# Wider weight blocks in fewer slots, and a shorter row ring, in a hybrid encoder layer

### Which function is being tuned?

```python
z = rmsnorm(x) @ w_in                       # 1024 -> 5632 columns
o_a = band attention(q, k, v + cache)       # 8 heads of 64
o_b = gated linear recurrence(f, i, q)      # 4 heads of 128
h = x + (sigmoid(gate_a) * (o_a @ w_branch_a) + sigmoid(gate_b) * (o_b @ w_branch_b)) @ w_out
# PEER: for every row, 8 heads pick 16 of 16384 experts by product keys
q = rmsnorm(h) @ w_query                    # 1024 -> 2048
idx, gate = top 16 of the sums of the two key halves, softmax
hid = gelu(einsum('nd,nhkd->nhk', rmsnorm(h), u_tab[idx]))
y = rmsnorm(h + einsum('nhk,nhkd->nd', gate * hid, v_tab[idx]))
```

### Which lines change?

Weight blocks have 512 columns (2 MB, 16 KB of each partition) and there are two slots for them, 32 KB in place of 24 KB. The row ring has eight slots of 4 KB in place of ten, so that both together take the same 64 KB. A product stays as it was: 128 columns of weights as the stationary operand, or 256 as the moving one; the order of the products stays too. The branch weights stay at half a slot's depth. The number of blocks asked for ahead at a stage's border is the number of slots, and so becomes two.

```diff
@@ -43,8 +43,8 @@
 STAGES = "ABCDEFGHI"
 KV = 6
 CACHE = 2
-NW = 3
-R = 10
+NW = 2
+R = 8
 ND = 8
 ON_PE = frozenset(range(1, TOPK, 2))
 
@@ -163,36 +163,28 @@
             for s in range(nc_ // P):
                 products.append((g, stage, b, "fm", what, c0 // P + s, s, None))
         else:
-            for ti in range(len(GROUPS[g])):
-                products.append((g, stage, b, "tm", what, c0, 0, ti))
+            for s in range(nc_ // 256):
+                for ti in range(len(GROUPS[g])):
+                    products.append((g, stage, b, "tm", what, c0 + 256 * s, s, ti))
 
     for g in range(len(GROUPS)):
-        for c in (0, 256):
-            add(g, "B", "w_in", 8, c, 256, "fm", "q")
-        for c in (512, 768):
-            add(g, "B", "w_in", 8, c, 256, "fm", "k")
-        for c in (1024, 1280):
-            add(g, "B", "w_in", 8, c, 256, "tm", "v")
+        add(g, "B", "w_in", 8, 0, 512, "fm", "q")
+        add(g, "B", "w_in", 8, 512, 512, "fm", "k")
+        add(g, "B", "w_in", 8, 1024, 512, "tm", "v")
+        for i in range(2):
+            add(g, "D", "w_in", 8, 3584 + 512 * i, 512, "fm", "gate")
+            add(g, "D", "w_a", 4, 512 * i, 512, "fm", "branch")
+        add(g, "E", "w_in", 8, 1536, 512, "fm", "f")
+        add(g, "E", "w_in", 8, 2560, 512, "fm", "qb")
+        add(g, "E", "w_in", 8, 2048, 512, "tm", "i")
+        add(g, "E", "w_in", 8, 3072, 512, "tm", "g")
+        for i in range(2):
+            add(g, "G", "w_in", 8, 4608 + 512 * i, 512, "fm", "gate")
+            add(g, "G", "w_b", 4, 512 * i, 512, "fm", "branch")
+        for i in range(2):
+            add(g, "H", "w_out", 8, 512 * i, 512, "tm", "o")
         for i in range(4):
-            add(g, "D", "w_in", 8, 3584 + 256 * i, 256, "fm", "gate")
-            if i % 2:
-                add(g, "D", "w_a", 4, 512 * (i // 2), 512, "fm", "branch")
-        for c in (1536, 1792):
-            add(g, "E", "w_in", 8, c, 256, "fm", "f")
-        for c in (2560, 2816):
-            add(g, "E", "w_in", 8, c, 256, "fm", "qb")
-        for c in (2048, 2304):
-            add(g, "E", "w_in", 8, c, 256, "tm", "i")
-        for c in (3072, 3328):
-            add(g, "E", "w_in", 8, c, 256, "tm", "g")
-        for i in range(4):
-            add(g, "G", "w_in", 8, 4608 + 256 * i, 256, "fm", "gate")
-            if i % 2:
-                add(g, "G", "w_b", 4, 512 * (i // 2), 512, "fm", "branch")
-        for i in range(4):
-            add(g, "H", "w_out", 8, 256 * i, 256, "tm", "o")
-        for i in range(8):
-            add(g, "I", "w_query", 8, 256 * i, 256, "fm", "query")
+            add(g, "I", "w_query", 8, 512 * i, 512, "fm", "query")
     return blocks, products
 
 
@@ -263,7 +255,7 @@
         T1 = T12[:, 0]
         T2 = T12[:, 1]
         skT = T12[:, :, :, :].rearrange("p a b c -> p (a b c)")
-        wring = sb("wring", [P, NW, 2048])
+        wring = sb("wring", [P, NW, 4096])
         bias = sb("bias", [P, 2, WIN])
         S_tile = sb("S_tile", [P, HB, 2, P])
         S_mid = sb("S_mid", [P, HB, P])
@@ -574,7 +566,7 @@
                                        start=(k == 0), stop=(k == nk - 1))
                     else:
                         _, rows, c0 = GROUPS[g][ti]
-                        mm = pe.matmul(PS[0:rows, n % 2, 0:ncol], act_in[:, k, c0:c0 + rows], w[:, k, :],
+                        mm = pe.matmul(PS[0:rows, n % 2, 0:256], act_in[:, k, c0:c0 + rows], w[:, k, 256 * s:256 * (s + 1)],
                                        start=(k == 0), stop=(k == nk - 1))
                 mm.then_inc(pj_ready, 1)
 
```

### What did one profiled run look like?

One profiled execution on the slowest core, in us unless ns is written; L12 is line 12 of the kernel. 1 busy time (PEld: TensorE's weight loads), 2 busy tenths in 40 slices (PEclk: granted clock), 3 DMA queues, 4 the chain that ended last, 5 costly groups with the idle time before them and its releaser, 6 DMA issues. The chain is left out here.

```text
span 4564.8 us, 36423 instructions
## 1 busy us (share of the span) xinstructions
PE 3189.1 (70%) x11064; PEld 1989.1 (44%) x11064; DVE 3105.8 (68%) x6491; ACT 836.7 (18%) x2078; POOL 2666.4 (58%) x2349
## 2 busy tenths in 40 slices
PE   4968558896777468976774588858765677666555
PEld 3847314463454235643551266526431345343211
DVE  0142995648749976578589856685799765858865
ACT  1221112212111113122111222211121122111100
POOL 0001565646746666567456756575677765757776
PEclk9769657598888678988986788978887778887768
DMA  5416657989999899999998999999999999999998
GB/s 127 134 49 184 169 152 188 239 266 342 337 324 373 305 350 346 382 339 336 348 347 315 345 314 380 345 313 351 339 376 347 364 361 370 372 381 370 358 366 337
DMA packets 531664, 1408.39 MB, mean 309 GB/s; under 512 B 47952, under 2 KB 223568, under 8 KB 530704
## 3 DMA queue, kind: packets, MB, share of 16 engines
q0 software_dynamic: 317856, 1149.91, 70.4%
q1 hardware_dynamic: 211088, 246.98, 16.8%
q10 hardware_dynamic: 2528, 9.18, 0.6%
HBM read 1385.98 MB, written 19.92 MB: 308 GB/s over the span
## 5 line engine op out<-in xcount | busy, mean ns | idle before, releaser
L857 PE MATMUL PS<-ring,diag 128*128 128x512 f32 (+1 forms) x2304 | 1546.0, 811 | 973.1 <-DMA ring<-in_peer_v,idx 781.5
L557 POOL DMA_INDIRECT ring<-in_peer_v,idx x1152 | 1341.3, 1164 | 760.9 <-PE PS L857 391.7
L557 POOL DMA_INDIRECT ring<-in_peer_u,idx x1152 | 1306.9, 1134 | 701.4 <-issue 323.5
L1557 DVE CUSTOM_DVE_ANT_0 ring<-ring,xt 128x1024 f32<-128x1024 f32 (+1 forms) x1152 | 1397.5, 1221 | 430.3 <-DMA ring<-in_peer_u,idx 295.3
L857 PEld LDWEIGHTS PS<-ring,diag 128*128 128x128 f32 (+1 forms) x2304 | 498.3, 236 | 1740.8 <-issue 1568.7
L573 PE MATMUL PS<-xnT,wring 128*128 128x256 f32 (+2 forms) x3840 | 770.1, 362 | 137.2 <-ACT arena L1139 57.8
L1567 DVE SCALAR_TENSOR_TENSOR acc<-ring,wk,acc 128x1024 f32<-128x1024 f32 (+1 forms) x576 | 739.3, 1284 | 114.5 <-DMA ring<-in_peer_v,idx 89.3
L573 PEld LDWEIGHTS PS<-xnT,wring 128*128 128x128 f32 x3840 | 688.4, 201 | 254.2 <-issue 164.7
L543 POOL DMA_DIRECT2D xt<-xn_scr x9 | 5.5, 606 | 416.7 <-DMA xn_scr<-arena 416.7
L577 PE MATMUL PS<-wring,xnT 128*128 128x256 f32 (+1 forms) x864 | 197.7, 388 | 17.7 <-DMA wring<-in_w_in 17.7
L1173 ACT ACTIVATE diag<-ident,wk 128x128 f32<-128x128 f32 (+1 forms) x576 | 189.0, 384 | 65.2 <-DVE wk L1545 29.1
(11 more groups left out here) (179 smaller groups left out, 2614.6 us busy)
## 6 DMA issues: line engine op xcount, KB each, us to landing
wring<-in_w_in SPq DMA_DIRECT2D x110, 1024.0 KB
wring<-in_peer_query SPq DMA_DIRECT2D x40, 1024.0 KB
wring<-in_w_out SPq DMA_DIRECT2D x20, 1024.0 KB
ring<-in_peer_u,idx POOLq DMA_INDIRECT x1152
ring<-in_peer_v,idx POOLq DMA_INDIRECT x1152
bias<-rel_scr SPq DMA_DIRECT2D x80, 144.0 KB
wring<-in_w_branch_a SPq DMA_DIRECT2D x10, 1024.0 KB
wring<-in_w_branch_b SPq DMA_DIRECT2D x10, 1024.0 KB
```

What stands on the lines that cost most here:

```text
L557: pool.indirect_dma_start(ring[0:tile_rows[tn], n % R, :], None, u_tab if kind == "u" else v_tab, bass.IndirectOffsetOnAxis(ap=idx[0:tile_ ...
L857: mm = pe.matmul(PS[0:rows, 6 + half, :], diag[0:rows, seq % ND, 0:rows], ring[0:rows, n % R, 512 * half:512 * (half + 1)], start=(h == 0 ...
L1557: dve.tensor_tensor_reduce(row, row, xt[0:rows, s, :], 1.0, 0.0, ALU.mult, ALU.add, hid[0:rows, m % 2, k:k + 1]).then_inc(dve_used, 1)
```

### How long did it take before?

| | |
|---|---|
| time, median of 3 runs | 4585.59 us (4573.83 to 4586.09) |
| profiled execution, its own time | 4566.57 us |
| its span in the profile | 4564.8 us |
| PE, DVE, POOL, ACT busy | 70%, 68%, 58%, 18% |
| DMA bytes and packets | 1408.39 MB, 531664 |
| mean granted TensorE clock | 0.799 |

### What was expected?

From about 1000 us on the gather of expert rows was taken to bound the kernel; +100 us of idle DMA time and -30 us for packets were netted to about +65 us: 4650 us, range 4550 to 4750.

### What happened to the run time?

New time over old: 1.0306, so slower.

The change makes the kernel slower: 4721.46 us (median of 8 runs, 4707.91 to 4736.75) against 4581.85 us for the kernel before, measured beside it (8 runs, 4571.73 to 4586.2). The ratio is 1.0306, with a 95% interval of 1.0287 to 1.0326: about 140 us more. The profiled execution of the kernel after has a span of 4733.8 us.

A forecast was written before the change was run, and what follows sets the result against it.

The forecast's parts named there:

- +100: Row ring beside the gather: two slots less give less cover in each pile-up, 100 us more DMA idle time.
- -30: Weight loads: about 87,000 fewer packets save about 45 us, perhaps 30 of them where DMA sets the pace.
- TensorE's waits for weights should change little: Weight slots: products and order stay, and two blocks of 512 run further ahead than three of 256; no size given.
- The gain of the larger packets: Weight loads: rows of 1 KB become 2 KB in 170 of 190 blocks, at an estimated 8 ns fixed per packet.
- The cover of the row ring: Gather: a row of 512 KB lands in about 1.45 us, so two slots less are 2.9 us less cover per pile-up.
- 35 pile-ups: Gather: GpSimd's 251 waits for row slots, assumed to be about 35 times when VectorE sits in a mixer step.

### Why was the prediction wrong?

The prediction said 4650 us, with 4550 to 4750 us as the range; the time was 4721.46 us against 4581.85 us. Slower was right, and the time lies in the range, but the loss was forecast as about 65 us (its terms, +100 and -30, give 70) and is 140 us. That the time still lies in the range is partly luck: one term was too large by 58 us, the other too small by 108.

**The main cause.** Two weight slots in place of three cost more than the shorter row ring. With the weights alone changed to two slots of 512 columns, and ten row slots kept, the kernel took 4658.77 us against 4585.49 us, a ratio of 1.0171 (1.0137 to 1.0205). With the row ring alone cut from ten to eight slots it took 4624.39 us, a ratio of 1.0092 (1.0056 to 1.0127). It is the number of slots, and not the size of the blocks alone: two slots of 256 columns with ten row slots were slow as well, 4662.5 us against 4572.8 us, a ratio of 1.0201 (1.0177 to 1.0225). The traces show where two slots cost: with the weights alone changed, the two gate stages (D and G, whose gate blocks alternate with half-filled blocks of branch weights) took 70 us longer over the five groups, of 90 us between the profiled executions; with the row ring alone 4 of 61; with the memory of the two slots cut into four slots of 256 columns, and eight row slots, they took no longer than before the change.

**The step that failed: "TensorE's waits for weights should change little".** The prediction reasoned that two blocks of 512 columns run further ahead than three of 256, and so put the weights at a gain of 30 us; alone they cost about 78. Two such blocks hold more columns, but a slot is filled again only when its last product is done. With three slots two blocks are left to cover a load of 1 MB; with two slots one block is left to cover 2 MB, and a block of branch weights fills only half its slot. In one place that both traces have, the load was asked for 17.8 us ahead of its products before the change; after it the products began 12.0 us behind the request, with TensorE standing for 3.4 us. In all, TensorE's waits for weights grew from 82.6 to 112.8 us, of which the very first load is 46.5 and 48.2. TensorE takes its steps in the fixed order, so it gives back its expert rows late too: there GpSimd waited 11.35 us for a row slot in place of 5.36, and the DMA engines moved 192 GB/s in place of 382 for 16 us. A wait of 3.4 us, with 2.8 us of slower matmuls behind it, thus became some 6 us of the gather. Some 20 us of the loss come ahead of the first gather, which starts at 461.7 in place of 442.1 us; with two slots of 512 and ten row slots it started at 462.4 us, with two slots of 256 at 446.5 us, so this part belongs to the blocks of 2 MB.

**The gain of the larger packets: right in size, and not seen in the time.** About 45 us of DMA time were estimated, of which 30 were to count. The hardware queue's packet time fell from 767 to 720 us, 47 us. But the time in which the DMA engines had no packet, as a mean of the 16, grew by 190 us, from 548 to 738 us. A saving on an engine counts only while that engine is kept supplied.

The Trainium skill, in "DMA: Bandwidth & Descriptors", section Bandwidth, advises transfers of 1 MiB or more. Both sizes of block meet that. The packet time here agrees that larger is cheaper (767 to 720 us, from 1 MB to 2 MB and from rows of 1 KB to rows of 2 KB); the kernel's time shows that this was not what it lacked.

**The cover of the row ring: fewer slots did cost, but the size was off.** The prediction counted 35 pile-ups, times in which row slots are not given back, at 2.9 us each, 100 us. The row ring alone cost about 42 us, as much as 14 such pile-ups. It had taken the number 35 from 251 waits without looking at how many of them ran the queue dry. It also laid the pile-ups to VectorE; with the row ring alone changed GpSimd's wait for slots grew more for TensorE (391.7 to 457.9 us) than for VectorE (327.6 to 356.1 us). With two slots less again, six, the kernel took 4959.23 us in its one execution: the price per slot is not constant, it has a knee. Where the gather runs alone, ten and eight slots both move 355 GB/s, and six 313.

The Trainium skill, in "Perfetto Trace Analysis", section Optimization Strategy, says that the same gap coming again on the engine that should be saturated can mean too little memory for the next tile, by number of buffers or tile size. The trace agrees: GpSimd waited 942 us for row slots (544.4 on TensorE and 397.2 on VectorE) in place of 719, and the DMA share of the long middle fell from 0.95 to 0.91; which of the two memories was short it doesn't say.

**The two errors together.** Forecast were +100 for the row ring and -30 for the weights. Measured one at a time they are +42 and +78, and changed together they cost 140; the 20 us beyond the sum are within what the measurements leave uncertain.

**What stays open.** Four slots of 256 columns, in the same memory as the two of 512, with eight row slots, took 4636.66 us (ratio 1.0148, 1.0122 to 1.0174). That shows that half of the loss hangs on how the memory is cut. But with only 56.0 us of waits for weights they were no faster than three slots, which waited 78.6 us (ratio 1.0092, measured on another chip beside its own kernel before). So the sum of TensorE's waits for weights does not rank the kernels by itself. Against three slots, four took 12 us longer in the first stage of projections (q, k, v) and 6 in the last (the query of the experts). Why, was not traced; weights that are asked for further ahead and compete with the gather are a possible cause that no run tested.

The four slots given back only in pairs took 4670.51 us (ratio 1.0225), with 57.4 us of such waits. They lost 25 us against four slots given back singly in the stage of the product with w_out, where the x rows stand behind more weights in the same queue (VectorE waited 76.0 us for them with pairs and 65.3 us without), and nothing in the gate stages. So that run doesn't say how the loss of the gate stages splits between a slot that is given back late and a block that must land whole. No run had three slots of 512 columns, and none put the x rows on another queue.

### What carries over to other kernels?

Judge a ring by what is left loaded when a slot comes free, and by how long its refill then takes under the load of the moment, not by the bytes it holds: two slots leave one block as cover, however large the blocks are. Before trading slots for wider blocks, read from the trace how far ahead of its use a load is issued (17.8 us here, for 1 MB that landed only just in time beside the gather), and how far ahead it can still be issued when fewer blocks are left; and remember that an engine that works in order passes a wait on to every buffer that it frees. Test the two sides of a trade of memory apart: here one was counted too dear and the other, counted as a gain, was the dearer.

### What did the runs show of the hardware that was not expected?

TensorE's short wait for weights also cost it clock. In the 16 us around the place above the granted clock was 1.00 before the change, the higher of its two levels (2.4 GHz), with the engine busy throughout, and 0.79 after it, where the engine had stood idle for 3.37 us: the 32 matmuls behind the wait took 10.01 us, at a granted clock of 0.71 in that stretch, and the next 32, at 1.00 again, 7.07 us.

```profile
2278.77 7.07 PE L565 MATMUL PS<-xnT,wring 128*128 128x256 f32 x32
```

So the wait cost about as much again in slower matmuls (10.01 - 7.17 = 2.8 us) as it lasted.

How long a load took to land differed with the gathers beside it. From the request for 1 MB to its products before the change (17.84 us, the load landing only just in time), and from the request for 2 MB to its products after it (11.96 us, with TensorE waiting at the end):

```profile
2159.20:2177.04 17.84, 17.46 (x72) 13.22 (x72) 6.30 (x12) 5.39 (x11) 9.06 (x10) 1.00 1.03 396
```

```profile
2255.25:2267.21 11.96, 8.60 (x36) 6.46 (x35) 8.18 (x16) 1.84 (x6) 3.83 (x4) 0.96 1.03 396
```

The DMA engines moved 396 GB/s in both, but GpSimd issued ten gathers in the first stretch and four in the second (the counts behind POOL's 9.06 and 3.83 us). Twice the bytes of weights landed in two thirds of the time, with fewer rows of experts beside them.
